# One stage for turning and retention, and sparse attention two query tiles at a time, in the first mixer of a hybrid decoder

## The chip, the cores and the metric

The kernel runs on one core of a Trainium2 chip. The number that counts is the device time of one execution in microseconds. Before the change the median of three runs is 2645.9 us (2641.56 to 2646.16). All arithmetic named here is in f32 unless a row says bf16.

## The reference

The program is a two-layer decoder trunk over 512 tokens of width 1024. Layer 0 has a mixer made of retention (4 heads) and sparse attention (8 query heads over one key and value head), then a mixture of experts; layer 1 has a state-space mixer and again a mixture of experts. The change touches the mixer of layer 0 alone:

```python
def even_mixer(h, pos, rel_bias, w_in, ret_norm_g, dsa_q_g, dsa_k_g, w_out):
    qr, kr, vr, gr, qa, ka, va, qi, ki, wi = split(h @ w_in, EVEN_SPLITS)
    y_ret = retention(qr, kr, vr, pos)                    # 4 chunks of 128 tokens
    y_ret = rmsnorm(y_ret, ret_norm_g) * silu(gr)
    y_att = dsa_attention(qa, ka, va, qi, ki, wi, pos, rel_bias, dsa_q_g, dsa_k_g)
    return concatenate([y_ret, y_att]) @ w_out

# retention, per chunk c and head h: q and k rotated, k scaled
inner = (q_c k_c^T) * d_intra;  u_c = (k_c * zeta)^T v_c
y_c = inner v_c + (q_c * xi) r_c;   r_{c+1} = r_c * chunk_decay + u_c

# attention, per query: top-128 keys by an indexer's score; q and k normalised by rmsnorm
logits = q k^T / 8 + rel_bias[bucket(pos_q - pos_k)]   # only the chosen keys
y = softmax(logits) v
```

## The kernel before

Work is laid out on 128 partitions; P is 128, NT = 4 the number of token tiles, RH = 4 and AH = 8 the heads of retention and attention. Each phase function is one block: every engine runs its own program in written order, semaphores order the engines among each other, and no engine starts the next block before all have ended this one. Four blocks matter.

`phase_even_in` computes the input projection `proj` in six column blocks in the order of `EVEN_ORDER`. Block 3 holds the gate, which ScalarE takes out through Silu, block 2 the values of retention. In the same block VectorE finds the top keys and sums the modulation rows, and GpSimd rotates q and k and scales the attention's q and k by their rms.

`phase_even_turn` (L730) transposes q, k, the attention's queries and its keys on TensorE, four 128x128 transposes each, into PSUM banks. ScalarE takes out q (L798) and the even attention heads (L802), VectorE takes out k (L811), the odd heads (L818) and the keys (L820). VectorE then makes `qxT` (q times xi, L824) and a chain of small tables for the relative bias (L827 to L836). GpSimd makes `kz`, and SyncE loads the gains, positions and bias rows.

`phase_retention` (L839) goes through the four chunks. TensorE makes scores (L858) and u (L862), then y (L875, L878). VectorE multiplies scores by the decay (L910), the gate by the norm gain (L913), squares and sums y (L905, L906), and updates the state (L926, L928). After the last chunk it normalises all of y at once (L936) and multiplies it by the gate (L938). Then TensorE transposes y (L885) and ScalarE writes it into `yT` (L897).

`phase_attention` (L945) works on 32 tiles, each of 16 queries times 8 heads = 128 rows, from the last queries to the first. Eight tiles each see 512, 384, 256 and 128 keys. For a tile TensorE multiplies queries and keys (64 rows of the array, L968), adds the mask (bf16, L970) and the relative bias as 12 bf16 products of 32 columns with step functions of the key's position (L976). The four step functions of a tile are compares: two on VectorE and two on GpSimd (L1043). VectorE takes the row's extreme (L1061), ScalarE the exponential with its sum (L1014), VectorE the reciprocal (L1063) and the scaling (L1064), TensorE transposes (L986), ScalarE copies out (L1022), TensorE multiplies by the values (64 columns of the array, L995) and ScalarE stores into `yT` (L1028). TensorE runs one tile ahead of the transposes and two ahead of the value product; buffers are double.

Of the kernel before, what the change touches and what calls it, by code (L numbers as in the profile page):

```python
# [24 lines left out]
P = 128  # L25
# [15 lines left out]
EVEN_ORDER = (5, 0, 1, 4, 2, 3)  # L41
# [341 lines left out]
def phase_even_in(g, hT, proj, early, m, yT):  # L383
# [7 lines left out]
             "scored", "causal", "own", "rotated", "sq", "ms", "rstd", "normed")  # L391
# [30 lines left out]
    with ExitStack() as local:  # L422
# [15 lines left out]
        temp = sb("temp", [P, 2, 256])  # L438
        flat = yT[:, :, :].rearrange("p j n -> p (j n)")
# [5 lines left out]
        with nc.Block() as block:  # L445
            @block.sync
            def _(sp):
# [28 lines left out]
                sp.dma_start(pos_i[:, :], g.dram["positions"].rearrange("(t p) -> p t", p=P)).then_inc(s.pos, 16)  # L476
                for n in range(HELD):
                    load_ada(n)
# [16 lines left out]
            def _(pool):  # L495
# [32 lines left out]
                pool.tensor_tensor(ka, ka, rs[:, :, 8:9].broadcast_to([P, NT, DH]), ALU.mult).then_inc(s.normed, 1)  # L528

# [197 lines left out]
def phase_even_turn(g, proj, m):  # L727
# [4 lines left out]
    s = sems(g, "turn", "load", "rep", "repd", "chain", "q_gain", "tr", "ev_a", "ev_v", "odd", "kz", "quad", "quadT", "pos")  # L732
    ident = const(g, "ident")
    with ExitStack() as local:
        sb = lambda n, sh, dt=F32: local.enter_context(nc.sbuf_tensor(f"turn_{n}", sh, dt))
# [4 lines left out]
        rest = sb("rest", [P, 4, AH])  # L740
        with nc.Block() as block:
            @block.sync
            def _(sp):
# [11 lines left out]
                sp.dma_start(m.ret_gain[:, :], g.dram["ret_norm_g"].rearrange("h d -> (h d)").partition_broadcast(P)).then_inc(s.rep, 16)  # L755
                sp.dma_start(g.gate_b[:, 0, :], g.dram["mod"][0, 2 * D:3 * D].partition_broadcast(P)).then_inc(s.rep, 16)
                sp.wait_ge(s.rep, 160)

            @block.gpsimd
            def _(pool):  # L760
                pool.memset(m.rel[:, 1, :], 0.0).then_inc(s.repd, 1)
                for t in range(NT):
                    k = proj[:, t, 512:1024].rearrange("p (h d) -> p h d", d=RDK)
                    pool.tensor_tensor(m.kz[:, t, :].rearrange("p (h d) -> p h d", d=RDK), k,
                                       const(g, "zeta").unsqueeze(2).broadcast_to([P, RH, RDK]), ALU.mult).then_inc(s.kz, 1)
                pool.tensor_copy(m.expand[:, :].rearrange("p (q h) -> p q h", h=AH),
                                 ident.unsqueeze(2).broadcast_to([P, P, AH])).then_inc(s.kz, 1)
                pool.wait_ge(s.load, 96)
                pool.tensor_copy(m.pos_row[:, :], m.pos_row_i[:, :]).then_inc(s.kz, 1)

            @block.tensor
            def _(pe):
                def turn(b, srcs, rows=P):
                    for t in range(NT):
                        tr = pe.transpose(bank(g, b)[0:rows, t * P:(t + 1) * P], srcs[t], ident)
                    tr.then_inc(s.tr, 1)

                pe.transpose(bank(g, 7)[0:4, 0:P], const(g, "quad"), ident).then_inc(s.quad, 1)
                for h in range(RH):
                    turn(h, [proj[:, t, h * P:(h + 1) * P] for t in range(NT)])  # L780
                for h in range(RH):
                    if h == RH - 1:
                        pe.wait_ge(s.quadT, 1)
                    turn(4 + h, [proj[:, t, 512 + h * P:512 + (h + 1) * P] for t in range(NT)])
                for r in range(AH // 2):
                    pe.wait_ge(s.ev_a, r + 1)
                    turn(r, [proj[:, t, QA + r * P:QA + (r + 1) * P] for t in range(NT)])
                pe.wait_ge(s.ev_v, 1)
                turn(4, [proj[:, t, KA:VA] for t in range(NT)], DH)
                pe.wait_ge(s.ev_v, 2)  # L790
                pe.wait_ge(s.quadT, 2)
                pe.matmul(bank(g, 5)[:, 0:P], quadT[:, :], pos_quad[:, :], start=True, stop=True).then_inc(s.pos, 1)

            @block.scalar
            def _(act):
                for h in range(RH):
                    act.wait_ge(s.tr, h + 1)
                    act.copy(m.qT[:, h, :], bank(g, h)).then_inc(s.ev_a, 1)  # L798
                act.wait_ge(s.q_gain, 1)
                for r in range(AH // 2):  # L800
                    act.wait_ge(s.tr, 2 * RH + r + 1)
                    act.activation(m.qaT[:, :, 2 * r], bank(g, r)[0:DH, :], ACT.Copy, scale=m.q_gain[0:DH, :]).then_inc(s.ev_a, 1)  # L802

            @block.vector
            def _(dve):
                link = Chain(dve, s.chain)
                dve.wait_ge(s.quad, 1)
                dve.tensor_copy(quadT[:, :], bank(g, 7)[0:4, 0:P]).then_inc(s.quadT, 1)
                for h in range(RH):
                    dve.wait_ge(s.tr, RH + h + 1)  # L810
                    dve.tensor_copy(m.kT[:, h, :], bank(g, 4 + h)).then_inc(s.ev_v, 1)  # L811
                dve.wait_ge(s.load, 96)
                dve.tensor_copy(pos_quad[:, :], m.pos_quad_i[:, :]).then_inc(s.quadT, 1)
                dve.tensor_scalar(m.q_gain[:, :], q_gain[:, :], -DH ** -0.5, None, ALU.mult).then_inc(s.q_gain, 1)
                dve.wait_ge(s.q_gain, 1)
                for r in range(AH // 2):
                    dve.wait_ge(s.tr, 2 * RH + r + 1)
                    dve.tensor_scalar(m.qaT[:, :, 2 * r + 1], bank(g, r)[DH:P, :], m.q_gain[DH:P, :], None, ALU.mult).then_inc(s.odd, 1)  # L818
                dve.wait_ge(s.tr, 2 * RH + AH // 2 + 1)
                dve.tensor_scalar(m.kaT[:, :], bank(g, 4)[0:DH, :], m.k_gain[0:DH, :], None, ALU.mult).then_inc(s.ev_v, 1)  # L820
                for h in range(RH):
                    dve.wait_ge(s.ev_a, h + 1)
                    xi = const(g, "xi")[:, h * P:(h + 1) * P].unsqueeze(1).broadcast_to([P, NT, P])
                    dve.tensor_tensor(m.qxT[:, h, :].rearrange("p (t n) -> p t n", t=NT),  # L824
                                      m.qT[:, h, :].rearrange("p (t n) -> p t n", t=NT), xi, ALU.mult)
                dve.wait_ge(s.rep, 160)
# [1677 lines left out]
```

## Time and profile before

| | us |
|---|---|
| median of 3 runs | 2645.9 |
| the profiled execution | 2649.24 |
| its span, first to last instruction | 2647.4 |
| input projection (58.7 to 269.16) | 210.5 |
| turning (269.16 to 287.57) | 18.4 |
| retention (287.57 to 315.46) | 27.9 |
| attention (315.46 to 410.16) | 94.7 |
| output projection (410.16 to about 467) | 56.8 |

A stage's length is read from one handover between blocks to the next; the four last stages of the table follow each other with nothing between them. The rest of the span, mostly the two mixtures of experts and the state-space mixer, holds no line that the change touches.

### The profile page before, as it was taken

What the parts mean: (1) busy time and instruction counts of PE and PEld (TensorE: products, weight loads), DVE (VectorE), ACT (ScalarE), POOL (GpSimd) and SP (SyncE); (2) the same over time, 40 slices, a digit from 0 to 9 for tenths busy, and PEclk for the clock granted to TensorE, in tenths of its full rate; (3) what the DMA queues carried; (4) which work ended last, traced back from release to release, by engine and by line L of the source; (5) the groups of instructions that cost most, each with busy time, mean ns of one, the idle gap of its engine ahead of it and who ended that gap; (6) DMA issues with size and microseconds to landing.
All of it is one profiled execution on the core that took longest, in us unless ns stands there. A gap on an engine that the chain in (4) does not pass through costs nothing. (4 is left out here: it accounts for less than half of the span.)

```text
span 2647.4 us, 26042 instructions
## 1 busy us (share of the span) xinstructions
PE 2391.5 (90%) x8852; PEld 1175.9 (44%) x8857; DVE 1054.4 (40%) x2131; ACT 528.3 (20%) x1440; POOL 388.3 (15%) x408
## 2 busy tenths in 40 slices
PE   6999699799999999975999998959799999989996
PEld 2433454454444444432444447844454444434442
DVE  2799662443333223225003324950353333222225
ACT  2113241211111111101002215930211111111110
POOL 0441370011111111100000001300001111111110
PEclk8999799889999999987999997979899999999998
DMA  6865201859989899977222202010568989989977
GB/s 245 324 238 191 80 1 46 328 219 401 379 344 404 343 381 415 408 295 265 91 69 79 71 11 80 1 69 27 224 245 348 381 338 399 382 326 417 410 318 307
DMA packets 167233, 655.23 MB, mean 247 GB/s; under 512 B 27146, under 2 KB 28330, under 8 KB 132798
## 3 DMA queue, kind: packets, MB, share of 16 engines
q1 hardware_dynamic: 105376, 460.59, 44.8%
q10 hardware_dynamic: 32640, 125.84, 12.1%
q0 software_dynamic: 29088, 67.16, 6.5%
q8 instruction: 72, 1.18, 0.2%
q14 instruction: 57, 0.47, 0.0%
HBM read 627.24 MB, written 65.06 MB: 261 GB/s over the span
## 5 line engine op out<-in xcount | busy, mean ns | idle before, releaser
L1496 PE MATMUL ps<-w_ffn,work_ffn 128*128 128x512 f32 (+1 forms) x2080 | 711.3, 610 | 19.3 <-issue 16.3
L1496 PEld LDWEIGHTS ps<-w_ffn,work_ffn 128*128 128x128 f32 (+1 forms) x2080 | 275.2, 168 | 386.7 <-issue 386.7
L1522 PE MATMUL ps<-ring,moe_ffn_hidT 128*128 128x512 f32 (+1 forms) x1040 | 362.1, 606 | 4.1 <-DVE moe_ffn_hidT L1817 2.2
L1811 DVE TENSOR_TENSOR moe_ffn_hid<-moe_ffn_hid,ps 128x256 f32<-128x256 f32 x98 | 41.3, 421 | 626.4 <-ACT moe_ffn_hid L1629 626.4
L1342 POOL DMA_INDIRECT parts_scratch<-work_ffn,moe_ffn_index_out x98 | 99.1, 1012 | 946.9 <-DVE work_ffn L1827 946.3
L1629 ACT ACTIVATE moe_ffn_hid<-ps 128x256 f32<-128x256 f32 x98 | 37.6, 384 | 962.0 <-PE ps L1496 962.0
L2041 PE MATMUL ps<-hT,ring 128*128 128x512 f32 x512 | 222.5, 592 | 0.0
L1827 DVE TENSOR_TENSOR work_ffn<-ps,gate_b 128x512 f32<-128x512 f32 x196 | 135.5, 692 | 177.4 <-PE ps L1522 177.4
L1522 PEld LDWEIGHTS ps<-ring,moe_ffn_hidT 128*128 128x128 f32 (+1 forms) x1040 | 132.1, 167 | 164.8 <-issue 161.3
L2112 DVE SCALAR_TENSOR_TENSOR ssd_in_conv<-ps,ssd_in_tapsT,ssd_in_conv 128x511 f32<-128x511 f32 (+2 forms) x96 | 71.9, 749 | 269.5 <-ACT ssd_in_conv L2078 267.2
L578 PE MATMUL ps<-ring,hT 128*128 128x512 f32 (+1 forms) x384 | 166.8, 586 | 2.0 <-PEq L285 2.0
L1100 PE MATMUL ps<-ring,yT 128*128 128x512 f32 x384 | 166.8, 597 | 1.8 <-PEq L2350 1.1
L1622 ACT ACTIVATE work_ffn<-ps,shift,scale 128x128 f32<-128x128 f32 x392 | 147.7, 457 | 84.2 <-PE ps L1479 84.2
L2041 PEld LDWEIGHTS ps<-hT,ring 128*128 128x128 f32 x512 | 96.0, 190 | 114.8 <-issue 113.8
L1806 DVE TENSOR_SCALAR work_ffn<-ps,scale,shift 128x128 f32<-128x128 f32 x392 | 133.4, 402 | 28.3 <-PE ps L1479 28.3
L1479 PEld LDWEIGHTS ps<-consts,work_ffn 128*128 128x128 f32 x784 | 99.7, 191 | 66.2 <-issue 51.3
L1335 POOL DMA_INDIRECT work_ffn<-rows_scratch,moe_ffn_index_in x98 | 99.9, 1019 | 146.9 <-issue 47.5
L1479 PE MATMUL ps<-consts,work_ffn 128*128 128x128 f32 x784 | 108.1, 281 | 11.6 <-DMA work_ffn<-rows_scratch,moe_ffn_index_in 11.6
L1100 PEld LDWEIGHTS ps<-ring,yT 128*128 128x128 f32 x384 | 73.4, 192 | 94.0 <-issue 94.0
L2041 PE MATMUL ps<-ring,hT 128*128 128x512 f32 x256 | 111.8, 600 | 0.0
L578 PEld LDWEIGHTS ps<-ring,hT 128*128 128x128 f32 x384 | 70.8, 190 | 91.2 <-issue 91.2
L646 DVE SCALAR_TENSOR_TENSOR ada_acc<-ada_piece,cond,ada_acc 128x1024 f32<-128x1024 f32 x70 | 97.0, 1386 | 14.1 <-DMA ada_piece<-ada_w_dram 11.9
(371 smaller groups left out, 2292.4 us busy)
## 6 DMA issues: line engine op xcount, KB each, us to landing
w_ffn<-exp_w_dram SPq DMA_DIRECT2D x260, 1024.0 KB, 14.2
ring<-exp_w_dram ACTq DMA_DIRECT2D x120, 1024.0 KB, 17.3
ada_piece<-ada_w_dram SPq DMA_DIRECT2D x40, 1024.0 KB, 5.3
w_ffn<-parts_scratch SPq DMA_DIRECT2D x16, 2048.0 KB, 10.7
ring<-ssm_w_in_dram SPq DMA_DIRECT2D x24, 1024.0 KB, 5.1
ring<-even_w_in_dram SPq DMA_DIRECT2D x10, 1024.0 KB, 8.5
ring<-exp_w_dram SPq DMA_DIRECT2D x10, 1024.0 KB, 11.9
ring<-ada_w_dram SPq DMA_DIRECT2D x8, 1024.0 KB, 12.4
```

Source lines behind the costliest of these rows:

```text
L578: mm = pe.matmul(bank(g, t)[:, 0:width(i)], hT[:, k, t * P:(t + 1) * P], it.buf[:, j * BANK:j * BANK + width(i)], start=(k == 0), stop=(k ...
L646: dve.scalar_tensor_tensor(a, w_j, c_j, a, ALU.mult, ALU.add).then_inc(s.sum, 1)
L1100: mm = pe.matmul(bank(g, 4 * nb + t), yT[:, k, t * P:(t + 1) * P], it.buf[:, j * BANK:(j + 1) * BANK], start=(k == 0), stop=(k == kc - 1))
L1335: pool.indirect_dma_start(rows[:, n % 2, :], None, g.dram["rows"], bass.IndirectOffsetOnAxis(index_in[:, c:c + 1], 0), bounds_check=T - 1, ...
L1342: pool.indirect_dma_start(parts, bass.IndirectOffsetOnAxis(index_out[:, c:c + 1], 0), y[:, n % 2, :], None, bounds_check=T * TOPK - 1, oob ...
L1479: tr = pe.transpose(bank(g, j // 4)[:, (j % 4) * P:(j % 4 + 1) * P], rows[:, n % 2, j:D:KD], ident)
L1496: mm = pe.matmul(bank(g, 2 + n % 2)[k * part:(k + 1) * part, :].rearrange("p (w n) -> p w n", w=2), rowsT[:, n % 2, j, k * part:(k + 1) * ...
L1522: mm = pe.matmul(bank(g, 5 + half)[k * part:(k + 1) * part, :], hidT[:, n % 2, j * P + k * part:j * P + (k + 1) * part], slots[:, (u.w + k ...
L1622: act.activation(rowsT[:, n % 2, j, :], bank(g, 1)[:, (j - 4) * P:(j - 3) * P], ACT.Identity, scale=scale[:, j:j + 1], bias=shift[:, j:j + ...
L1806: dve.tensor_scalar(rowsT[:, n % 2, j, :], bank(g, 0)[:, j * P:(j + 1) * P], scale[:, j:j + 1], shift[:, j:j + 1], ALU.mult, ALU.add).then ...
L1827: dve.tensor_tensor(y[:, n % 2, at], bank(g, 5 + half), g.gate_b[:, 1, at], ALU.mult).then_inc(s.weighted, 1)
L2041: mm = pe.matmul(bank(g, t), lhsT, rhs, start=(k == 0), stop=(k == 7))
```

## The change

`phase_even_turn` and `phase_retention` become one block, `phase_retention`. Its first transposes are as before; the scores of chunk 0 follow at once, the scores of chunk c+1 are multiplied ahead of y of chunk c, and the decay of chunk c+2 is applied in chunk c. The transposes of the attention's queries stand between the chunks. Squares go from VectorE to ScalarE (Square with its sum, one per head and chunk), normalising and gating become one instruction per head and chunk, and the multiplication of the gate by the gain goes to GpSimd in `phase_even_in`, for which blocks 2 and 3 of the projection change places. Queries and keys of the attention are laid out on 64 partitions for even tiles and on the other 64 for odd ones.

`phase_attention` handles pairs of tiles. The two products of queries and keys of a pair use the two row halves of the array and are cut into two parts by keys, alternating; the two value products use the two column halves, alternating. Buffers are for four tiles. For the 16 tiles with 512 or 384 keys VectorE makes three of the four step functions, GpSimd one, and the scaling is done by ScalarE.

```diff
-EVEN_ORDER = (5, 0, 1, 4, 2, 3)
+EVEN_ORDER = (5, 0, 1, 4, 3, 2)
 # phase_even_in, SyncE ahead of its first load; GpSimd at its end
+sp.dma_start(gain[:, :], g.dram["ret_norm_g"]...partition_broadcast(P)).then_inc(s.gain, 16)
+for t in range(NT):
+    pool.wait_ge(s.ev, 4 * EVEN_ORDER.index(3) + t + 1)
+    pool.tensor_tensor(gate, gate, gain[:, :], ALU.mult).then_inc(s.gated, 1)
 # phase_retention, TensorE behind the first eight turns
+scores(0)
+queries(0)
+for c in range(NT):
+    if c + 1 < NT:
+        scores(c + 1)
+    pe.wait_ge(s.decayed, c + 1)
...
+    if c + 1 < NT:
+        queries(c + 1)
 # ScalarE
+def evict(c):
+    act.copy(y[:, c, :], bank(g, 2 + c % 2)).then_inc(s.y_out, 1)
+    for h in range(RH):
...
+        act.activation(junk[:, :], bank(g, 2 + c % 2)[:, head(h)], ACT.Square,
+                       accum_out=ss[:, c, h:h + 1]).then_inc(s.sq, 1)
...
+for c in range(NT):
+    evict(c)
+    if c + 1 < NT:
+        even(c + 1)
+    root(c)
 # VectorE, in chunk c behind the state's update
+    if c + 2 < NT:
+        decay(c + 2)
+    odd(c)
+    mean(c)
+    gated(c)
 # phase_attention, TensorE
+parts = 2 if w > P else 1
+for part in range(parts):
+    for i in pair(p):
+        pe.matmul(bank(g, i % 4)[:, at], m.qaT[group(i), a:a + 16, :]..., m.kaT[group(i), at], ...)
...
+for k in range(nk):
+    for i in pair(p):
+        at = DH * (i % 2)
+        mm = pe.matmul(bank(g, 6 + p % 2)[at:at + DH, 0:P], proj[:, k, VA:QI],
+                       probT[:, i % 4, k * P:(k + 1) * P], ...)
 # VectorE
+for p in range(NPAIR):
+    if p + 1 < NPAIR:
+        for i in pair(p + 1):
+            make_steps(dve, i, range(split(i)), s.steps_v)
+    for i in pair(p):
+        largest(i)
+    for i in pair(p):
+        norm(i)
 # ScalarE: exp, exp, scaled, scaled, turned, turned (pair before), store, store (pair p - 3)
```

VectorE in the middle of retention, before: one chunk, from the state's update of chunk 1.

```order
L928 SCALAR_TENSOR_TENSOR ret_state<-ret_state,ps 128x128 x4
L910 TENSOR_TENSOR ret_inner<-ps,consts 128x512
L913 TENSOR_TENSOR proj<-proj,ret_gain 128x512
L905 TENSOR_TENSOR proj<-proj 128x512
L906 TENSOR_REDUCE ret_ss<-proj 128x4
```

VectorE in the same chunk now; `qaT` is the odd half of the attention's queries, L931 the normalising and gating of y.

```order
L966 SCALAR_TENSOR_TENSOR ret_state<-ret_state,ps 128x128 x4
L945 TENSOR_TENSOR ret_inner<-ps,consts 128x512
L918 TENSOR_SCALAR qaT<-ps,q_gain 64x256 x2
L924 TENSOR_SCALAR ret_ss<-ret_ss 128x4
L925 RECIPROCAL ret_ss<-ret_ss 128x4
L931 SCALAR_TENSOR_TENSOR ret_y<-ret_y,ret_rs,proj 128x128 x4
```

The gate's product and the squares are gone from it; taking out queries, normalising and gating stand in it.

TensorE in attention at 512 keys, before: one tile's round.

```order
L968 MATMUL ps<-kaT,qaT 128x512
L970 MATMUL ps<-mask,expand 128x512
L976 MATMUL ps<-att_steps,delta 32x512 x12
L986 MATMUL ps<-consts,att_prob 128x128 x4
L995 MATMUL ps<-att_probT,proj 64x128 x4
```

TensorE there now: one pair's round.

```order
L1025 MATMUL ps<-mask,expand 128x512 x2
L1032 MATMUL ps<-kaT,qaT 128x256 x4
L1039 MATMUL ps<-att_steps,delta 32x512 x24
L1052 MATMUL ps<-consts,att_prob 128x128 x8
L1063 MATMUL ps<-att_probT,proj 64x128 x8
```

The mask stands first, the query product is in four pieces of 256 keys, and each kind of work comes once in a pair.

VectorE in attention at 512 keys, before: one tile's round.

```order
L1043 TENSOR_SCALAR att_steps<-pos_row,pos_edge 128x512 x2
L1061 TENSOR_REDUCE att_nmax<-ps 128x1
L1063 RECIPROCAL att_inv<-att_total 128x1
L1064 TENSOR_SCALAR att_prob<-att_prob,att_inv 128x512
```

VectorE there now: one pair's round.

```order
L1124 TENSOR_SCALAR att_steps<-pos_row,pos_edge 128x512 x6
L1138 TENSOR_REDUCE att_nmax<-ps 128x1 x2
L1143 RECIPROCAL att_inv<-att_total 128x1 x2
```

Six compares stand for twice two, and the scaling has left VectorE.

## Rows read from the trace of the kernel before

**Rows 1.** Page, part 1: busy time, share of span, instructions by engine.

```profile
PE 2391.5 (90%) x8852; PEld 1175.9 (44%) x8857; DVE 1054.4 (40%) x2131; ACT 528.3 (20%) x1440; POOL 388.3 (15%) x408
```

**Rows 2.** Windows by stage: length, busy us by engine (instructions), PEclk, DMA share, GB/s.

```profile
269.16:287.57 18.41, 8.41 (x56) 8.04 (x56) 11.73 (x24) 6.29 (x8) 5.75 (x7) 0.69 0.25 58
287.57:315.46 27.89, 19.14 (x136) 18.30 (x136) 18.01 (x35) 6.19 (x10) 0.00 (x0) 0.83 0.00 1
315.46:410.16 94.70, 88.96 (x716) 46.98 (x721) 61.27 (x160) 41.18 (x161) 71.05 (x64) 0.93 0.13 46
```

**Rows 3.** Timeline, PE, one tile of 512 keys: start, us, line, operation.

```profile
335.93 1.12 PE L968 MATMUL ps<-kaT,qaT 64*128 64x512 f32 x2
336.98 0.39 PE L970 MATMUL ps<-mask,expand 128*128 128x512 bf16 x1
337.30 0.85 PE L976 MATMUL ps<-att_steps,delta 128*32 128x512 bf16 x12
338.08 0.66 PE L986 MATMUL ps<-consts,att_prob 128*128 128x128 f32 x4
338.67 1.09 PE L995 MATMUL ps<-att_probT,proj 128*64 128x128 f32 x8
339.69 1.12 PE L968 MATMUL ps<-kaT,qaT 64*128 64x512 f32 x2
```

**Rows 4.** Groups by form in attention: count, busy us, mean ns, idle before.

```profile
L1043 DVE TENSOR_SCALAR att_steps<-pos_row,pos_edge 128x512 bf16<-128x512 f32 x16 | 10.4, 694 | 4.5 <-PEq L851 4.5
L1043 DVE TENSOR_SCALAR att_steps<-pos_row,pos_edge 128x384 bf16<-128x384 f32 x16 | 8.3, 560 | 0.0
L1043 DVE TENSOR_SCALAR att_steps<-pos_row,pos_edge 128x256 bf16<-128x256 f32 x16 | 5.7, 398 | 0.0
L1043 DVE TENSOR_SCALAR att_steps<-pos_row,pos_edge 128x128 bf16<-128x128 f32 x16 | 3.8, 280 | 0.0
...
L1043 POOL TENSOR_SCALAR att_steps<-pos_row,pos_edge 128x256 bf16<-128x256 f32 x16 | 14.6, 923 | 5.2 <-PE ps L976 5.2
...
L1014 ACT ACTIVATE att_prob<-ps,att_nmax 128x128 f32<-128x128 f32 x8 | 2.9, 368 | 5.2 <-DVE att_nmax L1061 5.2
```

**Rows 5.** Timeline, ACT and DVE, softmax of one tile of 512 keys.

```profile
334.47 0.69 DVE L1061 TENSOR_REDUCE att_nmax<-ps 128x1 f32<-128x512 f32 x1 [0.70 <-PE ps L976]
...
335.20 0.69 ACT L1014 ACTIVATE att_prob<-ps,att_nmax 128x512 f32<-128x512 f32 x1 [3.15 <-DVE att_nmax L1061]
...
335.88 0.57 ACT L1022 COPY att_probT<-ps 128x512 f32<-128x512 f32 x1
...
336.01 0.16 DVE L1063 RECIPROCAL att_inv<-att_total 128x1 f32<-128x1 f32 x1 [0.84 <-ACT att_prob L1014]
336.21 0.83 DVE L1064 TENSOR_SCALAR att_prob<-att_prob,att_inv 128x512 f32<-128x512 f32 x1
```

**Rows 6.** Groups by form, whole span: expert products on the whole array and column halves.

```profile
L1496 PE MATMUL ps<-w_ffn,work_ffn 128*128 128x512 f32 x1056 | 474.6, 603 | 3.0 <-ACT work_ffn L1622 3.0
...
L1496 PE MATMUL ps<-w_ffn,work_ffn 128*64 128x512 f32 x1024 | 236.7, 616 | 16.3 <-issue 16.3
```

**Rows 7.** Timeline, DVE, turning stage: keys taken out and the wait for the loads.

```profile
273.70 2.48 DVE L811 COPY kT<-ps 128x512 f32<-128x512 f32 x4 [3.81 <-PE ps L775]
277.99 0.22 DVE L813 CAST turn_pos_quad<-pos_quad_i 4x128 f32<-4x128 int32 x1 [1.80 <-DMA pos_quad_i<-positions_dram]
```

**Rows 8.** Groups by form, turning and retention: queries and keys taken out, state updated.

```profile
L818 DVE TENSOR_SCALAR qaT<-ps,q_gain 64x512 f32<-64x512 f32 x4 | 4.0, 1124 | 0.0
...
L820 DVE TENSOR_SCALAR kaT<-ps,k_gain 64x512 f32<-64x512 f32 x1 | 0.7, 744 | 0.0
```

**Rows 9.** Groups by form, retention stage: DVE.

```profile
L910 DVE TENSOR_TENSOR ret_inner<-ps,consts 128x512 f32<-128x512 f32 x4 | 2.7, 686 | 2.4 <-PE ps L858 2.4
...
L928 DVE SCALAR_TENSOR_TENSOR ret_state<-ret_state,ps 128x128 f32<-128x128 f32 x8 | 1.8, 281 | 0.8 <-PE ps L878 0.8
```

**Rows 10.** Windows inside the state-space scan; columns as in rows 2.

```profile
1640.00:1660.00 20.00, 16.99 (x128) 15.82 (x128) 14.41 (x31) 19.81 (x74) 7.37 (x12) 1.00 0.00 1
```

More of the change, by code:

```diff
@@ L791, in _ @@
+                pe.wait_ge(s.qa_even, 3)
+                pe.wait_ge(s.qa_odd, 3)
+                turn(6, [proj[:, t, KA:VA] for t in range(NT)], DH).then_inc(s.ka, 1)
+                pe.wait_ge(s.qa_even, 4)
+                pe.wait_ge(s.qa_odd, 4)
                 pe.wait_ge(s.quadT, 2)
-                pe.matmul(bank(g, 5)[:, 0:P], quadT[:, :], pos_quad[:, :], start=True, stop=True).then_inc(s.pos, 1)
+                pe.matmul(bank(g, 7)[:, 0:P], quadT[:, :], pos_quad[:, :], start=True, stop=True).then_inc(s.pos, 1)
@@ new lines, in even, with root @@
+                def even(r):
+                    act.wait_ge(s.qa, r + 1)
+                    for half in range(2):
+                        ev = act.activation(tiles(half, 2 * r), tiles_of(bank(g, 6 + r % 2)[0:DH, :], half), ACT.Copy,
+                                            scale=m.q_gain[0:DH, :])
+                    ev.then_inc(s.qa_even, 1)
+                def root(c):
+                    act.wait_ge(s.ms, c + 1)
+                    act.activation(rs[:, c, :], ss[:, c, :], ACT.Sqrt).then_inc(s.rstd, 1)
@@ L815, in _, with decay @@
                 dve.wait_ge(s.q_gain, 1)
[L816 to L820, printed above, removed]
+                def decay(c):
+                    dve.wait_ge(s.inner, c + 1)
+                    dve.tensor_tensor(inner[:, c % 2, :], bank(g, c % 2), const(g, "decayT"), ALU.mult).then_inc(s.decayed, 1)
@@ L827, in _ @@
+                dve.wait_ge(s.ka, 1)
+                for half in range(2):
+                    dve.tensor_scalar(m.kaT[DH * half:DH * half + DH, :], bank(g, 6)[0:DH, :], m.k_gain[0:DH, :], None, ALU.mult)
+                dve.wait_ge(s.rep, 144)
                 link(dve.tensor_tensor(delta[:, :], m.rel[:, 1, :], m.rel[:, 0, :], ALU.subtract))
@@ L947, in phase_attention @@
+    NWIDE = sum(width(i) > 2 * P for i in range(NTILE))
+    split = lambda i: 3 if i < NWIDE else 2
+    pair = lambda p: (2 * p, 2 * p + 1)
+    group = lambda i: slice(DH * (tile(i) % 2), DH * (tile(i) % 2) + DH)
     with ExitStack() as local:
         sb = lambda n, sh, dt=F32: local.enter_context(nc.sbuf_tensor(f"att_{n}", sh, dt))
-        steps = sb("steps", [P, 2, 4, T], BF16)
-        prob = sb("prob", [P, 2, T])
-        probT = sb("probT", [P, 2, T])
-        nmax = sb("nmax", [P, 2])
```

416 lines of the change are left out of this document (220 added, 196 removed).

## The prediction

> **What bounds the kernel now.** I read the page first: TensorE is busy in 90% of the span, VectorE in 40% [rows 1]. That is a mean over very different stages, so next the windows by stage [rows 2]. The turning stage lasts 18.41 us and TensorE works in 8.41 of it; retention lasts 27.89 with TensorE at 19.14, partly at a granted clock below full. Neither is bound by one engine: they are chains that go from engine to engine. Attention lasts 94.70 us with TensorE busy in 88.96, VectorE in 61.27, ScalarE in 41.18, GpSimd in 71.05. There TensorE is the bound. Its timeline shows why: a tile of 512 keys starts at 335.93, the next at 339.69, so 3.76 us with no gap [rows 3]. By starts, the query product takes 1.05, the mask 0.32, the bias 0.78, the transposes 0.59, the values 1.02.
>
> **Merged stage, 46.3 us before (18.41 + 27.89).** I walk the new order with t = 0 at 269.16. TensorE makes eight turns and the scores of chunk 0, VectorE takes out k by 276.18. But VectorE's next instruction is the query gain, and that load lands with the positions at 277.99, t = 8.8 [rows 7]; the first decay stands behind it. From there VectorE sets the pace: gain and positions 0.3, two decays and four products for `qxT`, six times 0.62 = 3.7 (the decay's group shows 686 ns each, and instructions in a row overlap by about 0.07) [rows 9], so t = 12.8. Then each chunk costs: state 0.88 (four at 0.22, from 1.8 us for eight) [rows 9], decay 0.6, the odd queries 1.06 (half the old size twice; the old one took 4.0/4 = 1.0) [rows 8], mean and reciprocal 0.4, the way to ScalarE's root and back 0.4, normalising and gating 0.88 (priced as the state's update, the same form). That is 4.2. By the walk the four chunks end at 17.2, 21.4, 25.1 and 28.3, the last two shorter since decay and then state are missing, and the very last waiting for ScalarE's squares. Behind them stand the keys twice, 1.35 [rows 8], the bias chain 1.5, the position edges 0.35 and the handover 0.3: t = 32.0.
>
> ScalarE beside it: a copy 0.5, four squares of 128 elements at about 0.45 (the exponential of that size takes 0.37 [rows 4] and a square must await the one ahead), even queries 1.1, root 0.25: 3.65 a chunk, under the 4.2. Its table load ahead of the root is gone. TensorE needs at most 1.8 for y and 0.9 for scores. Squares on PSUM are not in the trace; between 0.35 and 0.6 each the chunk stays between 3.3 and 4.3, so they are at worst level with VectorE. What is moved to `phase_even_in`, four products on GpSimd, stands behind its last work there, beside VectorE's search for keys; GpSimd's whole work in the turning stage is 5.75 us for seven instructions [rows 2], so the four are under 6 and would cost up to that without the cover. One load of 256 KiB now stands ahead of SyncE's first pieces: +0.3, bounds 0 and 0.7. **Term: 46.3 - 32.0 - 0.3 = 14.0 us.** Bounds for the stage: 30, if each handover is 0.1 shorter, and 38, if each chunk takes 5.7 because squares and root do not fit beside VectorE or y runs at half clock.
>
> **Attention, 94.7 us before.** TensorE for a pair at 512 keys. A value product's step of 128 columns in two passes is 256/2.4 = 0.107 us; eight of them are 0.85, so of the 1.02 [rows 3] 0.17 goes to the change from one kind of work to the next. Each kind now comes once in a pair. Masks 2 x 0.21 and 0.09: 0.52. Bias as before less one switch: 1.42. Transposes 2 x (0.59 - 0.17) + 0.17: 1.01. For the values the evidence lies in the experts: on the whole array a product of 512 columns takes 474.6/1056 = 0.449 us, in alternating column halves 236.7/1024 = 0.231, so half [rows 6]. So the pair's values take about 1.1 in place of 2.04. Row halves are nowhere in the trace as alternating f32 products; I take the column halves' ratio with one step of lead-in, 1.24 in place of 2.10, and as the other bound no overlap at all, 1.87. Sum 5.3 us a pair, 7.52 before; the same way 4.2 at 384 keys, 3.1 at 256, 2.0 at 128.
>
> The Trainium skill, page "TensorE: Matmul & The Clock Gate", part 3 on packing small matmuls, states that a weight load overlaps a running matmul only where the row group differs. Column halves share their rows, so by that rule the value products of a pair would pay each load in full: about 16 x 0.05 more by the page's figure for a load, an estimate of 1.9 in place of 1.1, and some 2 us more for the stage. The experts' 0.231 against 0.449 speaks for the shorter value.
>
> So TensorE falls below the others and VectorE becomes the bound. Its loop per pair is the compares of the pair after the next, then from the first extreme to the last reciprocal. One compare in a row costs busy/8 less the mean: 10.4/8 - 0.69 = 0.61 at 512, and 0.48, 0.31, 0.20 for the others [rows 4]. The softmax chain: extreme at 334.47, exponential at 335.20, ScalarE free for the next at 335.88, reciprocal at 336.01 [rows 5]. The second tile's exponential starts 0.68 behind the first, its reciprocal is due 0.73 + 0.67 + 0.81 = 2.2 after the first extreme, and the loop goes on at 2.4 (2.06 at 384; 2.05 at 256 and 1.68 at 128 with VectorE's scaling). During these 2.4 VectorE works 1.6; before, TensorE's queue hid such waits, now they are on the path.
>
> Per pair: 512 keys 2.4 + 6 x 0.61 = 6.06, twice; with the narrower compares of the pair after next 2.4 + 2.88 = 5.28, twice; 384 keys 4.94 twice, then 4.3 twice, where VectorE would need 3.3 but TensorE's 4.2 and ScalarE's exponentials, scalings, copies and stores (4.3) decide; 256 keys 3.65 twice, GpSimd's four compares of 14.6/16 = 0.91 [rows 4], then 3.1 twice, TensorE; 128 keys 2.5, 2.5, 2.2. That is 61.9. Ahead stands the fill: twelve compares before the first extreme, 7.4. Behind it the drain, 4.8: softmax 1.7, two transposes and copies, values, four stores, handover. **Sum 74.1, so 20.6 us saved.** TensorE starts cold as before; the first two pairs need twice their 5.3 then, yet VectorE's fill is 7.4 and its period 6.06, and the debt is repaid from pair 2 on. The scaling on ScalarE, 0.57 like its copy [rows 5], lies inside the 6.06: ScalarE's load is 4.9. Bounds of the stage: 71, if hops are shorter than by rows 5, and 85, if pairs do not overlap on TensorE (6.8, 5.3, 3.8, 2.3 a pair: 83) and the start costs 2 more.
>
> **Sum.** 14.0 + 20.6 = 34.6. On the profiled execution's own time, 2649.2 - 34.6 = 2614.6; the median of the runs is 3.3 lower, so 2611.3, say 2612. What follows is a chain into the experts that waits for the mixer's end, so I expect the gain to be handed on in full.
>
> **Rivals.** (1) Halves do not overlap in f32: attention 83, a gain of 14.0 + 11.7 = 25.7, 2620. For it: no row halves in the trace; against it: rows 6 for columns. (2) The merged stage is a longer relay than walked: it holds four round trips from VectorE to ScalarE and back that retention did once for all chunks. At 38 us the time is 2618. (3) The other side: TensorE, now idle for part of each pair, is granted 1.2 GHz through attention. The stages before show that such a clock is real: 0.69 and 0.83 where TensorE pauses [rows 2]. Then a pair needs 10.6, 8.4, 6.2 and 4.0 and TensorE is the bound again: about 4.5, 3.8, 2.8 and 1.3 us more per pair, 50 for 16. Half clock for the eight wide pairs alone costs 33 and leaves 2645; through the whole stage 2661, slower. It decides from 35 of these 50 us. Against it: in the state-space scan TensorE works 16.99 of 20 us in short waits and keeps 1.00 [rows 10], which is the load I expect here, 5.3 of 6.06. (4) Shorter hops in both stages, 30 and 71: 2606. That the change does not do what it says is excluded by the order of instructions.
>
> **How the numbers follow.** Forecast, 2612 give or take 6: 0.60. Rival 1: 0.13. Rival 2: 0.16. Rival 4: 0.05. Rival 3 for the wide pairs 0.02, for all of them 0.04. Rivals 1 and 2 together give 2626. The range runs from 2603 to 2629 and leaves out rival 3 and the tails of the walk. A measurement of this kernel tells 0.2%, 5.3 us, from no change: faster 0.94, same 0.02, slower 0.04.
>
> **What would show it.** The merged block should last about 32 us, with VectorE's first decay right behind the cast that waits for positions, and ScalarE waiting more than VectorE. In attention a 512 pair should repeat in about 6.1 us, with the clock at 1.00 from the third pair on, VectorE waiting mainly for the exponential in its reciprocals, TensorE with gaps before its transposes; the query products should start about 0.25 apart, the stage should last about 74. I am wrong if TensorE has no gaps at 512 keys (halves do not overlap), if VectorE waits for the square's sums, or if PEclk is 0.5 in attention.

## The result, and the profile after

The changed kernel takes 2608.9 us (median of 4 runs, 2607.85 to 2610.14), the one before, on the same chip, 2646.0: ratio 0.9862, interval 0.9845 to 0.9879. A later set gave 2606.1 against 2642.1, ratio 0.9864 (0.9841 to 0.9886). Forecast was 2612. The profiled execution took 2610.14, its span 2608.3.

| us | before | before, again | forecast | after | after, again |
|---|---|---|---|---|---|
| input projection | 210.5 | 209.6 | +0.3 | 211.3 | 210.8 |
| turning and retention | 46.3 | 46.5 | 32.0 | 34.2 | 33.3 |
| attention | 94.7 | 95.0 | 74.1 | 70.7 | 69.8 |
| mixer's attention ends at | 410.1 | 409.9 | 34.6 sooner | 376.0 | 374.1 |
| rest of the span | 2237.3 | 2230.7 | handed on | 2232.3 | 2228.4 |

"Again" are further executions of the same two kernels. Attention ends 34.1 us sooner in the first pair and 35.8 in the second. The three stages by themselves save 35.2 and 37.2; ahead of them, in lines that the change does not touch, the kernel before takes 58.7 and 58.8 us, the changed one 59.8 and 60.2 and the ten variants 58.6 to 61.1. The rest scatters from 2226.9 to 2238.2 over the 14 profiled executions of this study, 2234.0 on average for the kernel before and 2232.0 for the twelve others. So the gain is handed on, and the 2 to 5 us by which it seems larger or smaller in single times are scatter of that part. For differences below about 5 us I therefore read stage lengths. The page, part 1, answers to [rows 1]:

```profile
PE 2359.4 (90%) x8896; PEld 1161.7 (45%) x8897; DVE 1046.4 (40%) x2141; ACT 542.5 (21%) x1494; POOL 373.7 (14%) x395
```

The windows answer to [rows 2], the same columns; first the merged stage, then attention, then a stretch inside attention:

```profile
271.10:305.31 34.21, 25.94 (x183) 23.76 (x183) 25.67 (x69) 18.44 (x56) 4.70 (x6) 0.89 0.08 25
305.31:376.01 70.70, 61.27 (x768) 39.08 (x768) 56.66 (x160) 50.14 (x177) 50.21 (x48) 0.91 0.17 61
...
332.00:356.00 24.00, 24.00 (x338) 16.80 (x341) 19.87 (x57) 20.91 (x71) 18.52 (x19) 1.00 0.01 3
```

In the merged stage VectorE works 25.7 of 34.2 us. In attention TensorE works 24.00 of 24.00 us from 332 to 356: in this execution it is still the bound there, which I had given to VectorE. VectorE works 19.87 of these 24.

**Merged stage.** Timeline of VectorE (start, us, line, operation, and in brackets the idle time ahead and who ended it):

```profile
279.71 0.15 DVE L940 TENSOR_SCALAR q_gain<-ret_q_gain 128x1 f32<-128x1 f32 x1 [1.66 <-DMA pos_quad_i<-positions_dram]
...
280.36 0.67 DVE L945 TENSOR_TENSOR ret_inner<-ps,consts 128x512 f32<-128x512 f32 x1
...
284.21 0.87 DVE L964 COPY ret_state<-ps 128x128 f32<-128x128 f32 x4
...
285.71 1.39 DVE L918 TENSOR_SCALAR qaT<-ps,q_gain 64x256 f32<-64x256 f32 x2
...
287.79 1.14 DVE L931 SCALAR_TENSOR_TENSOR ret_y<-ret_y,ret_rs,proj 128x128 f32<-128x128 f32 x4 [0.27 <-ACT ret_rs L892]
...
299.84 0.17 DVE L924 TENSOR_SCALAR ret_ss<-ret_ss 128x4 f32<-128x4 f32 x1 [0.57 <-ACT ret_junk L880]
```

The first decay stands right behind the cast, which follows the wait for the load, at t = 9.3 (walked 9.1), the state's copy starts at 13.1 (12.8). From there each chunk is about half a microsecond longer than walked: the odd queries take 1.39 and not 1.06, normalising and gating 1.14 and not 0.88. ScalarE's squares, one of the unknowns, cost less than assumed (0.40 each by starts), and only the last ones are waited for, 0.57; the root costs VectorE a wait of 0.27.

**Attention.** TensorE's timeline, one round that begins with the masks of a pair of 384 keys and what stands ahead of it; compare [rows 3]:

```profile
322.91 1.94 PE L1052 MATMUL ps<-consts,att_prob 128*128 128x128 f32 x8 [2.35 <-ACT att_probT L1096]
324.77 1.84 PE L1063 MATMUL ps<-att_probT,proj 128*64 128x128 f32 x16
326.54 0.60 PE L1025 MATMUL ps<-mask,expand 128*128 128x512 bf16 x2
327.08 1.14 PE L1032 MATMUL ps<-kaT,qaT 64*128 64x256 f32 x8
328.14 1.50 PE L1039 MATMUL ps<-att_steps,delta 128*32 128x512 bf16 x24
...
330.60 1.09 PE L1063 MATMUL ps<-att_probT,proj 128*64 128x128 f32 x16
331.62 0.50 PE L1025 MATMUL ps<-mask,expand 128*128 128x384 bf16 x2
332.05 0.92 PE L1032 MATMUL ps<-kaT,qaT 64*128 64x192 f32 x8
332.90 1.18 PE L1039 MATMUL ps<-att_steps,delta 128*32 128x384 bf16 x24
334.01 1.09 PE L1052 MATMUL ps<-consts,att_prob 128*128 128x128 f32 x8
335.03 1.09 PE L1063 MATMUL ps<-att_probT,proj 128*64 128x128 f32 x16
336.06 0.50 PE L1025 MATMUL ps<-mask,expand 128*128 128x384 bf16 x2
```

From mask to mask 5.08 us in the round ahead, all at 512 keys, and 4.44 in this one, with no gap. Sixteen value products for two tiles of 512 keys take 1.02 by starts, as eight did for one tile before, and the query products of two tiles 1.06, as those of one tile did (1.05). At 322.91 stands the one wait in a wide pair that I had not foreseen, 2.35 us: the transposes' bank is freed by the copies, which stand on ScalarE behind two scalings. The work behind it runs at a lower clock (0.71 on average from 324 to 328), 1.86 and 1.77 us by starts for what takes 1.03 and 1.02 later.

VectorE's compares in the same stage, timeline:

```profile
315.15 3.85 DVE L1124 TENSOR_SCALAR att_steps<-pos_row,pos_edge 128x512 bf16<-128x512 f32 x6
318.92 1.27 DVE L1138 TENSOR_REDUCE att_nmax<-ps 128x1 f32<-128x512 f32 x2
...
326.67 2.05 DVE L1124 TENSOR_SCALAR att_steps<-pos_row,pos_edge 128x384 bf16<-128x384 f32 x6
329.08 1.34 DVE L1138 TENSOR_REDUCE att_nmax<-ps 128x1 f32<-128x512 f32 x2 [0.36 <-PE ps L1039]
...
348.27 1.91 DVE L1124 TENSOR_SCALAR att_steps<-pos_row,pos_edge 128x256 bf16<-128x256 f32 x4
```

Six compares of 512 keys cost 3.85, 0.64 each, near the 0.61 of the sum. Six of 384 keys from 326.67 on cost 2.05, 0.34 each, and not 0.48; behind them VectorE waits for TensorE. GpSimd had run ahead and stood still at that time: windows, the fifth engine is GpSimd.

```profile
304.50:320.00 15.50, 12.27 (x106) 6.11 (x110) 14.40 (x26) 4.33 (x8) 14.55 (x8) 0.78 0.75 272
324.00:328.00 4.00, 4.00 (x30) 2.82 (x29) 3.25 (x11) 2.89 (x7) 0.00 (x0) 0.71 0.00 0
```

At 256 keys, where GpSimd works nearly without pause, four compares cost 1.91, 0.48 each, and not 0.31.

### The profile page after: what moved, and what is told of

It reads as the page before. It is cut to its first block and busy times, and to the rows that moved or that the text cites. A ratio compares the mean times of both kernels' runs of the same rounds, so it can differ in the third digit from the quotient of the medians.

```text
span 2608.3 us, 26137 instructions
## 1 busy us (share of the span) xinstructions
PE 2359.4 (90%) x8896; PEld 1161.7 (45%) x8897; DVE 1046.4 (40%) x2141; ACT 542.5 (21%) x1494; POOL 373.7 (14%) x395
```

## The experiments

The question is not whether the change pays but which of its parts pays how much, and why attention is 3.4 us below the sum while the merged stage is 2.2 above.

**One part alone.** The first run has only attention in pairs, the second only the merged stage.

```diff
 # e1_pairs_only, against the changed kernel
-EVEN_ORDER = (5, 0, 1, 4, 3, 2)
+EVEN_ORDER = (5, 0, 1, 4, 2, 3)
+def phase_even_turn(g, proj, m):      # as before, but qaT and kaT on both halves of the partitions
-def phase_retention(g, proj, m, yT):  # merged
+def phase_retention(g, proj, m, yT):  # as before
 # e2_merge_only, against the changed kernel
-def phase_attention(...):             # pairs
+def phase_attention(...):             # as before, a tile at a time
```

> The kernel before with the attention by pairs alone (turning and retention as before; only the layout of queries and keys that the pairs need). My theory: the two halves of the change are independent. Attention falls from 94.7 to about 71 us as in the changed kernel (70.8), the turning stage grows by about 2 us since queries are taken out in strided halves at 0.70 each and the keys twice; the time is 21 to 23 us below before, 2624. Rival: part of attention's gain comes from how the merged stage leaves the engines (clock, loads already there); then attention lasts over 73 us and the time stays above 2627.

> The changed kernel with the attention of before (queries and keys laid out as before). My theory: the merged stage lasts about 32.8 us (34.2 less what the strided halves cost), so 13.5 saved there, 0.9 lost at the start of the input projection by the gain's load; attention 94 to 95 us as before. Time 2633 to 2635. Rival: the merged stage gains only because its tail and the attention's fill overlap; then attention is longer than 96 us.

Pairs alone: 2618.7 us, ratio 0.9897 (0.9881 to 0.9914); attention 70.1, turning and retention 48.4, 2.1 more than before, since VectorE takes the odd queries out in eight halves there (5.60 us against 4.00) and the keys twice (1.50 against 0.74). The stages are as expected, the time is 5 us under the 2624 expected. Merged stage alone: 2630.7, ratio 0.994 (0.9922 to 0.9958); that stage 31.5, attention 92.2, where 32.8 and 94 to 95 were expected, so the time is under the 2633 to 2635 too. Its odd queries are taken out in four whole pieces. So 24.5 us come from attention and 14.8 from the merging where its strided halves are absent; with them 12.1. In the changed kernel attention gains 24.0, so by stages the parts agree with the whole within half a microsecond. By times they do not, 27.1 and 15.1 against 37.1: the rest of the span scatters, and the second run's attention, unchanged in its lines, is 2.5 us shorter than before. Its windows of the first 10 us of attention and of the rest:

```profile
303.49:313.49 10.00, 8.52 (x33) 2.48 (x34) 5.95 (x10) 2.06 (x3) 9.87 (x6) 0.50 0.89 322
313.49:395.64 82.15, 80.18 (x689) 43.92 (x687) 54.40 (x151) 39.11 (x158) 61.86 (x59) 1.00 0.04 13
```

Behind 10 us at half clock the clock is full. Over the same stretches of the kernel before it is 0.61 and 0.96, and attention is 2.5 us longer. That the merged stage ahead causes this was not tested.

**Where the decays stand.** They go into their own chunk, behind the gating of the chunk before. That is not their place in the kernel before either: there the decay of the next chunk follows the state's update at once, as VectorE's listing from before shows under "The change".

```diff
-                    if h == 0:
-                        decay(1)
+                    if c:
+                        decay(c)
-                    if c + 2 < NT:
-                        decay(c + 2)
```

> The changed kernel, but the decay of chunk c is applied at the start of chunk c and not two chunks ahead. Theory: VectorE sets the pace of the merged stage; the decay then stands right ahead of y of its chunk, so VectorE waits 1 to 2 us for y before it updates the state in chunks 1 and 2, and the stage lasts 36 to 38 us in place of 34. Rival: the stage is held by ScalarE and the waits are hidden; then it stays under 35.

The stage takes 46.45 us, as long as both stages before the change; the time is 2615.5 (one run). Both expectations are missed by 8 us or more: the relay is longer than I gave it. Its waits (us in total, times, longest) and VectorE's timeline:

```profile
ACT ret_y L876 <- PE ps L858: 16.4, 3, 5.8
...
PE ps L855 <- DVE ret_inner L945: 11.5, 3, 4.7
```

```profile
286.14 0.69 DVE L945 TENSOR_TENSOR ret_inner<-ps,consts 128x512 f32<-128x512 f32 x1
290.27 0.88 DVE L966 SCALAR_TENSOR_TENSOR ret_state<-ret_state,ps 128x128 f32<-128x128 f32 x4 [3.43 <-issue]
```

Three times TensorE waits for a decay, 11.5 us in all, and then ScalarE for y, 16.4 us in all; VectorE stands still for 3.4 and 3.9 us ahead of its state update. In the changed kernel TensorE waits for no decay in these chunks. Part of the loss is the clock. Windows of the products of y in the third chunk, here and in the changed kernel:

```profile
295.76:299.33 3.57, 3.57 (x16) 3.57 (x17) 0.00 (x0) 0.00 (x0) 0.00 (x0) 0.50 0.03 5
```

```profile
289.99:292.01 2.02, 2.02 (x16) 1.86 (x17) 1.94 (x4) 1.56 (x4) 0.00 (x0) 1.00 0.03 8
```

Those of the last three chunks together take 9.9 us here, at clocks of 0.60, 0.50 and 0.56 behind TensorE's waits, and 6.6 in the changed kernel, at 1.00, 1.00 and 0.66. So at least 3.3 of the 12.2 us come through the slower clock, the rest through the order. The run shows that decays which come this late cost as much as the merging gains. It does not show that they must stand two chunks ahead: one chunk ahead, right behind the state's update, was not run.

**Do column halves overlap?** The value products of a pair go to one column half, one tile after the other:

```diff
-                    for k in range(nk):
-                        for i in pair(p):
-                            at = DH * (i % 2)
-                            mm = pe.matmul(bank(g, 6 + p % 2)[at:at + DH, 0:P], ...
+                    for i in pair(p):
+                        for k in range(nk):
+                            at = P * (i % 2)
+                            mm = pe.matmul(bank(g, 6 + p % 2)[0:DH, at:at + P], ...
 # and the stores read from there
```

> The changed kernel, but the value products of both tiles of a pair in the same column half, one tile after the other. If TensorE is the bound from the third pair on and the column halves run side by side, the value products of a 512 pair last 1.9 us in place of 1.02, each pair at 512 and 384 keys grows by 0.6 to 0.9, those at 256 by less, and attention lasts 75 to 77 us. If VectorE is the bound, as I had forecast, attention stays within 1 us of 70.8. If a load of weights in the same rows were paid in full, the value products were no faster side by side, and nothing changes in them.

2614.3 us (one run), attention 74.7: 4.0 to 4.9 more. TensorE's timeline, a pair of 512 keys:

```profile
327.94 1.09 PE L1052 MATMUL ps<-consts,att_prob 128*128 128x128 f32 x8
328.97 1.96 PE L1063 MATMUL ps<-att_probT,proj 128*64 128x128 f32 x16
330.86 0.50 PE L1025 MATMUL ps<-mask,expand 128*128 128x384 bf16 x2
...
336.17 0.50 PE L1025 MATMUL ps<-mask,expand 128*128 128x384 bf16 x2
```

The same sixteen products take 1.89 by starts, against 1.02. The four rounds from 330.86 on last 5.31, 5.09, 4.65 and 4.65 us; in the first profile of the changed kernel they last 4.44, 4.22, 4.00 and 4.00. Each grows by the whole difference, 0.87 for sixteen products and 0.65 for twelve, so in these rounds TensorE has no slack in that profile. They hold 3.0 of the 4.0 us; in the narrow pairs a part of the difference is hidden. The 75 to 77 us expected for the stage are just missed.

**What a compare costs.** VectorE makes all four step functions, in the wide tiles (e5) or in all (e9); then GpSimd makes two of four everywhere (e4). The line is `split`; in e5 and e9 GpSimd's loop and TensorE's wait for it shrink with it:

```diff
-    split = lambda i: 3 if i < NWIDE else 2
+    split = lambda i: 4 if i < NWIDE else 2   # e5
+    split = lambda i: 4                       # e9
+    split = lambda i: 2                       # e4
```

> The changed kernel, but VectorE makes all four step functions of the 16 wide tiles and GpSimd none of them. In the changed kernel six compares of 384 keys last 2.05 us while GpSimd is idle, where the kernel before had 0.48 each. Theory: VectorE's compare runs at about half the time when GpSimd is not at work. Then a compare of 512 keys takes about 0.33 us here, the fill of 16 compares is 5.3 in place of 7.6 us, pairs stay bound by TensorE, and attention lasts 67 to 69 us. Rival: a compare costs 0.61 and 0.48 whatever GpSimd does; then the fill lasts 9.8 us, a pair at 512 keys 7.3, and attention about 80 us.

> VectorE makes all four step functions of every tile, GpSimd makes none in the whole stage. Theory (GpSimd at work is what makes VectorE's compares dear): compares of 256 and 128 keys take 0.25 and 0.20 us in a row or less instead of 0.47 and 0.24 of busy time, VectorE's load of a pair at 256 keys is eight compares at 0.26 plus extremes, reciprocals and scalings 2.0: 4.1 against TensorE's 3.1, so the narrow half gets longer by about 2 to 4 us and attention lasts 72 to 74. Rival (a compare costs 0.31 and 0.20 in a row, whoever works beside): 256 keys 4.5 and 128 keys 3.2 a pair, attention 76 to 78.

> GpSimd makes two of the four step functions of every tile, VectorE two. Theory: GpSimd becomes the bound of the wide pairs, four compares of 512 keys are 4 x 1.7 to 1.9 = 6.8 to 7.5 us a pair and of 384 keys 5.0 to 5.2, against TensorE's 5.1 and 4.2; the three pairs of 512 behind the fill cost 2 more each, the four of 384 about 0.9 more each: attention 78 to 81 us. Rival: TensorE stays the bound because buffers for four tiles let GpSimd run ahead, then 71 to 73.

VectorE's groups by form in attention (count, busy us, mean ns, idle), first e9, then the changed kernel:

```profile
L1123 DVE TENSOR_SCALAR att_steps<-pos_row,pos_edge 128x512 bf16<-128x512 f32 x32 | 12.9, 480 | 0.3 <-PEq L762 0.3
L1123 DVE TENSOR_SCALAR att_steps<-pos_row,pos_edge 128x384 bf16<-128x384 f32 x32 | 10.8, 412 | 0.0
L1123 DVE TENSOR_SCALAR att_steps<-pos_row,pos_edge 128x256 bf16<-128x256 f32 x32 | 8.7, 348 | 0.0
L1123 DVE TENSOR_SCALAR att_steps<-pos_row,pos_edge 128x128 bf16<-128x128 f32 x32 | 6.6, 279 | 0.0
```

```profile
L1124 DVE TENSOR_SCALAR att_steps<-pos_row,pos_edge 128x512 bf16<-128x512 f32 x24 | 14.7, 683 | 0.3 <-PEq L762 0.3
L1124 DVE TENSOR_SCALAR att_steps<-pos_row,pos_edge 128x384 bf16<-128x384 f32 x24 | 8.7, 429 | 0.0
L1124 DVE TENSOR_SCALAR att_steps<-pos_row,pos_edge 128x256 bf16<-128x256 f32 x16 | 7.5, 529 | 0.0
```

With GpSimd idle a compare in a row costs busy over count: 0.40, 0.34, 0.27, 0.21 us; 128 more keys cost 0.066. Beside GpSimd it was 0.61 and 0.48 at 512 and 384 [rows 4]: 128 more keys cost 0.13, twice as much. So at 512 keys thirty-two compares without GpSimd take less of VectorE than twenty-four with it. e5 expected 0.33 a compare and 67 to 69 us: missed, it is 0.40 and 69.6. In e9 eight compares of 256 keys take 2.17 us, and attention 73.3, inside the 72 to 74 expected: in the narrow half VectorE's eight compares are now too many, and the price without GpSimd beside it holds there too. Its time is 2617.5, ratio 0.9906 (0.9882 to 0.993).

In e4 attention takes 78.1, at the lower end of 78 to 81, the time 2620.3 (one run). TensorE's timeline, bias products:

```profile
315.96 1.50 PE L1039 MATMUL ps<-att_steps,delta 128*32 128x512 bf16 x24 [1.02 <-POOL att_steps L1124]
...
322.96 1.50 PE L1039 MATMUL ps<-att_steps,delta 128*32 128x512 bf16 x24 [2.98 <-POOL att_steps L1124]
...
329.34 1.50 PE L1039 MATMUL ps<-att_steps,delta 128*32 128x512 bf16 x24 [1.23 <-POOL att_steps L1124]
```

GpSimd holds the pairs of 512 keys at 6.2 to 7.0 us. Three compares to one is thus worth 7 to 8 us of the 24: two tiles at a time with the old share give only 16 to 17. At the start of the stage VectorE and GpSimd compare side by side; VectorE's timeline and GpSimd's group from 302.3 to 307.5:

```profile
302.28 5.24 DVE L1124 TENSOR_SCALAR att_steps<-pos_row,pos_edge 128x512 bf16<-128x512 f32 x8 [0.31 <-PEq L762]
```

```profile
L1124 POOL TENSOR_SCALAR att_steps<-pos_row,pos_edge 128x512 bf16<-128x512 f32 x3 | 5.8, 1927 | 23.6 <-POOLq L762 23.6
```

VectorE pays 0.66 a compare there. In e9, which starts beside the same loads but without GpSimd, the first sixteen take 6.4 us, 0.40 each. GpSimd is slowed as well: 1.93 us a compare, and 1.60 from 307.6 to 311.3, while VectorE stands still.

**The wait behind the scalings, and all small things together.** e10 puts the copies of the pair before ahead of the scalings; e12 does that, leaves the wide compares to VectorE and loads the gain later.

```diff
 # ScalarE, behind the exponentials of pair p
-                        for i in pair(p):
-                            if i < NWIDE:
-                                scaled(i)
+                    # here the copies of pair p - 1, as before
+                    if p < NPAIR:
+                        for i in pair(p):
+                            if i < NWIDE:
+                                scaled(i)
```

> The changed kernel with one exchange on ScalarE: the copies of the transposed pair before stand ahead of the scaling of this pair. In the changed kernel TensorE waits 2.35 us in the third pair, and a little in others, for the copy that frees the transposes' bank, and that copy stands behind two scalings which themselves wait for VectorE. Theory: the wait of about 2.4 us in the third pair goes, TensorE starts its transposes when the scaled tile is there; attention lasts 68 to 69.5 us in place of 70.7. Rival: TensorE only changes the name of what it waits for (the scaling, which now comes 1.1 us later), and attention stays between 70 and 72.

> The changed kernel with three edits: all compares of the wide tiles on VectorE, ScalarE's copies ahead of its scalings, and the gain's load behind the pieces of the modulation weights in place of ahead of them. Theory: 1.1 us less in the fill and start, 1 to 2 us less in TensorE's waits, about 1 us less in the input projection (210.3 in place of 211.3): 2600 to 2604. Rival: VectorE's eight compares a pair (3.2 us at 512 keys) make it the bound again as soon as TensorE's waits are gone; then attention stays at 69 to 70 us and the time at 2603 to 2606.

e10: 2610.0 us, ratio 0.9854 (0.983 to 0.9878), attention 69.8. The wait bears another name, for the scaling itself (L1089), 2.15 us, and is as good as there: removing the order did not remove the hop. The rival has the mechanism right; the 69.8 lies between what was expected (68 to 69.5) and the rival's 70 to 72. e12: 2609.0, ratio 0.9865 (0.9834 to 0.9897), attention 69.5. The expected 2600 to 2604 us is missed; the rival has attention right (69 to 70) and the time too low (2603 to 2606).

**The scatter.** All of these lie 1 us below the 70.7 of the changed kernel's first profile, so the kernels themselves had to be looked at again, with e5 beside them:

> The kernel before, unchanged, once more. In its first profile everything behind the mixer lasted 2237.3 us, in the changed kernel and in four variants 2231.2 to 2233.5. If that is scatter of one execution, the second profile of the kernel before shows 2231 to 2234 there, and the mixer alone explains the difference of the medians. If the change helps later stages as well, it shows 2237 again.

> The changed kernel as it is, to give the scatter of its time and a partner for the next two runs on the same chip. Both theories expect 2608 to 2612 us, the stage of turning and retention 34.2, attention 70.7; only the part behind the mixer may differ, by up to 5 us as among the earlier executions.

> The kernel in which VectorE makes all four step functions of the 16 tiles with 512 or 384 keys and GpSimd none. Theory: TensorE is the bound of the wide pairs, so taking GpSimd's compares away shortens attention only in its fill, 69.6 against 70.7 us as in the earlier execution: about 1 us less than the changed kernel beside it. Rival: the earlier 5 us gain of medians was real and came from somewhere else than attention; then it comes back here, 2604 beside 2609.

The changed kernel shows 69.8 this time and not the 70.7 expected, e5 69.7, and 2606.1 against 2609.1 us (ratios 0.9864 and 0.9867): the same. The kernel before takes 2643.0 (one run). e5's earlier 2603.6, e10 and e12 are therefore no improvements that can be told from the changed kernel, and nothing here beats it. What differs between its own two profiles is the clock; windows of the second, and VectorE's timeline there:

```profile
304.31:320.00 15.69, 10.26 (x108) 5.47 (x110) 14.23 (x25) 5.33 (x12) 15.56 (x9) 1.00 0.75 268
...
324.00:356.00 32.00, 31.38 (x426) 21.37 (x426) 26.31 (x76) 27.71 (x88) 23.41 (x23) 1.00 0.01 2
```

```profile
330.15 2.05 DVE L1124 TENSOR_SCALAR att_steps<-pos_row,pos_edge 128x384 bf16<-128x384 f32 x6
332.11 1.02 DVE L1138 TENSOR_REDUCE att_nmax<-ps 128x1 f32<-128x384 f32 x2
...
334.37 2.05 DVE L1124 TENSOR_SCALAR att_steps<-pos_row,pos_edge 128x384 bf16<-128x384 f32 x6
336.34 1.01 DVE L1138 TENSOR_REDUCE att_nmax<-ps 128x1 f32<-128x384 f32 x2
```

Here the clock is 1.00 from the start, in the first profile 0.78 up to 320 and 0.71 from 324 to 328. The lower clock at the start costs nothing: the fill of 7.57 us and VectorE's first two periods, 6.04 and 5.47, are the same in both. The 0.9 us lie in the five periods that follow, 4.69, 4.60, 4.43, 4.22 and 4.00 in the first profile, 4.49, 4.23, 4.23, 4.18 and 3.93 in the second. e7, with a window at 0.57 in that place, has the first profile's periods and 70.7; e10, whose products of that round run at full speed, has the second's and 69.8. No run changed the clock by itself.

The second profile also says which engine holds these pairs. From 324 to 341 VectorE goes from its compares into the extremes without a wait and TensorE has short gaps up to 334, so VectorE's loop is the bound there, at 4.2 to 4.5 us a pair. In the first profile TensorE is late by its slow round, and VectorE waits for it. The two are nearly level, and one slow round decides between them.

## Why the prediction was right, and where it was not

- **The whole, 34.6 us.** By the end of attention 34.1 and 35.8. Right in size, by two misses of opposite sign: in the first profile 2.2 us too little for the merged stage, 3.4 too much for attention. That they cancel is luck.
- **The merged stage, 32.0.** Measured 34.2 and 33.3. The order of the walk (loads, first decay, VectorE setting the pace, ScalarE under it) is confirmed. Its sum was 0.4 too generous in two places (12.8 and 4.2 are 17.0, not 17.2, and 28.3 with the four terms behind it is 31.8), which hides a part of the miss. Mis-sized are two terms: half-size queries with a strided write cost 0.70 and not 0.53 each, gating 0.29 and not 0.22. I had halved an instruction by its elements and priced another by a neighbour of the same form. The 0.9 us between the two profiles are 0.34 by which the load lands later, and the 0.57 for which VectorE waits for the last squares, which the second does not have; the products of y ahead of them ran at clock 0.66 in the first and at 1.00 in the second. What the sum does not say is how much hangs on the place of the decays: behind the gating they make the stage 46.45.
- **The input projection, +0.3.** It takes 210.0 to 211.3 us in the ten profiles of kernels that load the gain first, 209.1 to 210.5 in the four others: 1.0 more on average, above my upper bound of 0.7. The two groups overlap, so that the load is the cause is likely (e12, which loads the gain later, has 209.1) but not shown.
- **TensorE's pair.** 5.3 at 512 keys and 4.2 at 384 forecast; 5.08 measured from 326.54 to 331.62, and 4.00 for a round all at 384 keys. Row halves, of which the trace before had none, overlap too: eight query products of 256 columns take 1.06 by starts (bound without overlap 1.87).
- **VectorE becomes the bound: this step failed.** It holds for the first two pairs, 6.04 and 5.47 us against 6.06 and 6.06. Then the pairs come every 4.69, 4.60, 4.43, 4.22, 4.00 and 3.77, not 5.28, 5.28, 4.94, 4.94, 4.3 and 4.3, and TensorE works through. In the second profile VectorE does hold these pairs, but at 4.2 to 4.5, level with TensorE and not 0.7 above it. The failed number is the compare's price, taken from a stage in which GpSimd worked 71 of 95 us: 0.34 to 0.38 at 384 keys in place of 0.48. The change takes half of GpSimd's wide compares away, so the price falls with it. At 256 keys GpSimd keeps its share and hardly pauses, and the price is 0.48 in place of 0.31. The periods there are 4.16, 3.67, 2.79 and 2.99, not 3.65 twice and 3.1 twice; that they sum to 13.6 against 13.5 is luck. At 128 keys the sum is 6.4 (forecast 7.2). The periods sum to 57.2 in place of 61.9; the drain took 5.9 in place of 4.8, its last twelve stores 2.75 us by themselves.
- **Rival 1 (no overlap)** falls by e3 for columns and by the 1.06 us for rows. **Rival 2 (longer relay)** is the half-truth of the merged stage, 34.2 between 32 and 38, through prices and not hops. **Rival 3 (half clock)** showed in the cold start and for one round, at 323 to 326.5 us, and never held the stage. **Rival 4** has the right length of attention, 71, for the wrong reason: the hops are nearly as in [rows 5], 2.27 us from the first extreme to the next compares at 512 keys and not 2.4; the compares are not.
- **The signs to look for.** I wrote that TensorE without gaps would mean halves that do not overlap. In the first profile it has no gaps and they do overlap: one sign had two causes, and the products' own rows had to decide.

## What to carry to other kernels

A price read beside a busy neighbour belongs to that neighbour's load: when a change shifts work from GpSimd to VectorE, price what stays on VectorE anew. When two blocks are merged into a relay, walk it with each instruction in its new place and once in a later one; here three instructions of 0.68 us, placed behind the other work of their engine, cost 12 us, a quarter or more of it through TensorE's clock. Halves of the array are worth it for f32 products of 64 rows or columns once they alternate: here these products took half the time, and TensorE's round at 512 keys 5.08 us for two tiles in place of 7.5.

## What the runs showed of the hardware

- A compare from f32 to bf16 out of SBUF goes at about twice the pace per element when GpSimd is idle: 0.066 against 0.13 us per 128 elements. Beside a GpSimd that did not stop (e4), eight of 512 elements took 5.24 us, 0.66 each, while GpSimd's took 1.93 each: by these rows both are slowed, and neither is held until the other is done. The Trainium skill, page "SBUF — State Buffer", section "Who interferes with whom", has it that where a VectorE instruction in a two-port mode meets GpSimd, whoever comes second fully blocks for the whole of the other. If the compares run in such a mode, these rows go against it: one engine at a time, eight compares at 0.40 and nearly three at 1.60 would have taken about 7.5 us. Times on GpSimd are rough in these profiles.
- Alternating column halves took 1.02 us for sixteen f32 products, the same in one half 1.89. The Trainium skill, page "TensorE: Matmul & The Clock Gate", part 3, lets a weight load overlap a running matmul only where the row group differs. Column halves share their rows, and the measurement decides against the prediction's estimate of 1.9 by that rule.
- Two strided writes of 64x256 took 1.39 us; one of 64x512 took 1.15 in the same place (e2) and about 1.0 in a row of four [rows 8].
- The same kernel entered attention at clock 0.78 in one execution and 1.00 in another, without a difference in the first two pairs; the 0.9 us between them lie behind the round at 323 us.
- TensorE's clock fell behind its waits in e7: products of y that take 2.02 us at clock 1.00 took 3.57 at 0.50, behind a wait of 3.85.
